# First projection block in plain fp32 from a slot of its own, separate waits for the small inputs, gate steps reordered

### Which function is being tuned?

```python
h  = rmsnorm(x, norm_mix)
z  = h @ w_in                       # columns: qm km vm om, i/f gates (8), qd kd vd, gates gm gd
qk = silu(causal_conv(concat(qm, km), conv_w))
hm = sigmoid(om) * rmsnorm(mlstm(q, k, vm, i + b_i, f + b_f), m_gain)
hd = rmsnorm(diff_attention(qd, kd, vd, lam), d_gain) * (1 - lam_init)
x += (sigmoid(gm + b_gate) * (hm @ w_bm) + sigmoid(gd + b_gate) * (hd @ w_bd)) @ w_out
x += cross_attention(rmsnorm(x, norm_xattn), rmsnorm(mem, norm_mem), wq, wkv, wo)
x += moe_top4_of_32(rmsnorm(x, norm_ffn), w_r, b_r, w_gu, b_gu, w_dn, b_dn)
out = rmsnorm(x, norm_final)
```

### What does the change do?

The first block (qm) is loaded in two halves into ring slot 8, and TensorE multiplies it in one pass of plain fp32 with the unhalved transposed x, `XF`. x arrives in two halves with a semaphore each and is normalised and transposed by half; VectorE alone evacuates it with the gain, and a later step `halve` makes the fp32r halves. The small inputs get four semaphores (norm_mix, the other vectors, the gate weights, the rest). The small inputs of SyncE are issued behind the first block, and the next two blocks behind them with no wait. The upper and lower half of the gate columns (`wif`) are made before the first split. `lambda` moves behind `gates`, and `gates2` behind the first vm block.

```diff
-    normx split split vectors xT split split qm split split lambda gates km gates2 split split vm
+    normx normx vectors xT halve wif split split qm split split gates lambda km split split vm gates2
...
+        XF = mat[8]
...
-        head_row = QD[0:M_HEADS, 0:M_HEADS * P].rearrange("h (j p) -> h j p", p=P)
-        vec_rows = QD[0:NVEC, M_HEADS * P:(M_HEADS + 1) * P]
+        vec_rows = VM[0:NVEC, M_HEADS * P:(M_HEADS + 1) * P]
...
-            eng.wait_ge(split_made, 2 * n + h + 1)
+            eng.wait_ge(split_made, 2 * (n - 1) + h + 1)
+
+        def turn_of(n):
+
+            return (n + 1) // 2
...
-            sp.dma_start(nat(RES), x[0].rearrange("(t p) d -> p t d", p=P)).then_inc(x_in, 16)
+            for t in range(TT):
+                sp.dma_start(nat(RES)[:, t, :], x[0, t * P:(t + 1) * P, :]).then_inc(x_in[t], 16)
...
+            for h in range(2):
+                rows, cols = slice(h * D // 2, (h + 1) * D // 2), slice(h * KC * BLK // 2, (h + 1) * KC * BLK // 2)
+                sp.dma_start(ring[:, FIRST, cols].rearrange("p (k n) -> p k n", n=BLK),
+                             w_in[0][rows, COL["qm"]:COL["qm"] + BLK].rearrange("(k p) n -> p k n", p=P)
+                             ).then_inc(first_in[h], 16)
+            small_inputs()
             for n, (step, k) in enumerate(BLOCKS):
+                if n == 0:
+                    continue
                 w, c = sources[step] if step in sources else (w_in[0], COL[step])
                 c += k * BLK
-                if n == 1:
-                    small_inputs()
-                    sp.wait_ge(small_in, 16 * N_SMALL)
-                if n >= 2:
+                if n >= 3:
                     wait_split(sp, n - 2)
...
-                small(vec_rows[VCOL[name]:VCOL[name] + n, :], src)
-            small(w_if[:, :].rearrange("p (k n) -> p k n", k=KC),
-                  w_in[0][:, IF_COL:IF_COL + 2 * M_HEADS].rearrange("(k p) n -> p k n", p=P))
+                act.dma_start(vec_rows[VCOL[name]:VCOL[name] + n, :], src).then_inc(
+                    gain_in if name == "norm_mix" else vec_in, 16)
+            act.dma_start(w_if[:, :].rearrange("p (k n) -> p k n", k=KC),
+                          w_in[0][:, IF_COL:IF_COL + 2 * M_HEADS].rearrange("(k p) n -> p k n", p=P)).then_inc(w_if_in, 16)
...
-                    act.wait_ge(vec_cols, 1)
+                if step == "wif":
+                    act.wait_ge(w_if_in, 16)
+                    act.wait_ge(consts_done, CONSTS)
                     act.activation(w_if_used[:, 0], w_if[:, :].rearrange("p (c n) -> p c n", n=M_HEADS),
                                    ACT.Copy).then_inc(w_if_hi, 1)
                 elif step == "lambda":
+                    act.wait_ge(vec_cols, 2)
                     act.wait_ge(lam_sum, 2)
                     act.activation(lam_s[:, 2:4], lam_s[:, 0:2], ACT.Exp).then_inc(lam_exp, 1)
                 elif step == "normx":
-                    act.wait_ge(x_in, 16)
-                    root_mean_square(step, k, RES)
+                    act.wait_ge(x_in[k], 16)
+                    root_mean_square(step, k, RES, [k])
+                elif step == "halve":
+                    for h in range(2):
+                        wait_evacuated(act, TILE["xT", 0] + 2 * h + 1)
+                        cols = slice(h * D, (h + 1) * D)
+                        act.activation(XT[0][:, cols], XF[:, cols], ACT.Copy).then_inc(x_hi, 1)
                 elif step == "split":
-                    split(*divmod(k, 2))
+                    split(k // 2 + 1, k % 2)
...
                 if step == "vectors":
-                    dve.wait_ge(small_in, 16 * N_SMALL)
+                    dve.wait_ge(vec_ready, 1)
+                    dve.tensor_copy(vec[:, 0:KC], A[3][:, 0:KC]).then_inc(vec_cols, 1)
+                elif step == "wif":
                     dve.wait_ge(consts_done, CONSTS)
-                    dve.wait_ge(vec_ready, 1)
-
-                    link(dve.tensor_copy(vec[:, :], A[3][:, 0:NVEC]))
-                    v = vec[:, VCOL["diff_gain"]:VCOL["diff_gain"] + 1]
-                    dve.tensor_scalar(v, v, 1.0 - LAM_INIT, None, ALU.mult).then_inc(vec_cols, 1)
                     dve.wait_ge(w_if_hi, 1)
                     dve.tensor_tensor(w_if_used[:, 1], w_if[:, :].rearrange("p (c n) -> p c n", n=M_HEADS),
                                       w_if_used[:, 0].bitcast(f32), ALU.subtract).then_inc(w_if_split, 1)
                 elif step == "lambda":
                     for j in range(2):
                         last = dve.tensor_tensor_reduce(
-                            out=work_t[:, 0:D_DH], in0=lam_row[:, 2 * j * D_DH:(2 * j + 1) * D_DH],
+                            out=lam_row[:, 2 * j * D_DH:(2 * j + 1) * D_DH], in0=lam_row[:, 2 * j * D_DH:(2 * j + 1) * D_DH],
                             in1=lam_row[:, (2 * j + 1) * D_DH:(2 * j + 2) * D_DH], scale=1.0, scalar=0.0,
                             op0=ALU.mult, op1=ALU.add, accum_out=lam_s[:, j:j + 1])
                         last.then_inc(lam_sum, 1)
@@ -971,15 +988,37 @@
                     link(dve.tensor_tensor(lam_s[:, 0:1], lam_s[:, 3:4], lam_s[:, 2:3], ALU.subtract))
                     link(dve.tensor_scalar(neg_lam[:, :], lam_s[:, 0:1], -LAM_INIT, None, ALU.add))
                 elif step == "normx":
-                    normalise(step, k, RES, XN)
+                    normalise(step, k, RES, XN, [k])
+                elif step == "xT":
+                    dve.wait_ge(vec_cols, 1)
+                    gain = vec[:, 0:KC]
+                    for i in range(4):
+                        dve.wait_ge(tile_ready, TILE["xT", 0] + i + 1)
+                        dve.tensor_tensor(fm(XF)[:, 2 * i:2 * i + 2, :], bank[i][:, :].rearrange("p (c t) -> p c t", t=T),
+                                          gain[:, 2 * i:2 * i + 2].unsqueeze(2).to_broadcast([P, 2, T]),
+                                          ALU.mult).then_inc(evac["dve"], 1)
+                elif step == "halve":
+                    wait_evacuated(dve, TILE["xT", 0] + 3)
+                    for h in range(2):
+                        cols = slice(h * D, (h + 1) * D)
+                        dve.wait_ge(x_hi, h + 1)
+                        dve.tensor_tensor(XT[1][:, cols], XF[:, cols], XT[0][:, cols].bitcast(f32),
+                                          ALU.subtract).then_inc(x_halved, 1)
...
                 elif step in ("qm", "km"):
+                    if step == "qm":
+                        dve.wait_ge(vec_ready, 2)
+                        link(dve.tensor_copy(vec[:, KC:NVEC], A[3][:, KC:NVEC]))
+                        v = vec[:, VCOL["diff_gain"]:VCOL["diff_gain"] + 1]
+                        dve.tensor_scalar(v, v, 1.0 - LAM_INIT, None, ALU.mult).then_inc(vec_cols, 1)
+                        dve.wait_ge(vec_cols, 2)
                     convolve(step)
                 elif step == "gates":
+                    dve.wait_ge(small_in, 16 * N_SMALL)
...
-            keep_warm(12)
-            pe.wait_ge(consts_done, CONSTS)
-            pe.wait_ge(small_in, 16 * N_SMALL)
+            keep_warm(6)
+            pe.wait_ge(consts_done, 2)
+            pe.wait_ge(gain_in, 16)
+            pe.transpose(A[3][:, 0:KC], vec_rows[0:KC, :], ident[0:KC, 0:KC]).then_inc(vec_ready, 1)
+            keep_warm(6)
...
+            def whole_block():
+
+                w = ring[:, FIRST, :].rearrange("p (k n) -> p k n", n=BLK)
+                for i in range(2):
+                    n = TILE["qm", 0] + i
+                    wait_evacuated(pe, n - 4)
+                    for j in range(2):
+                        c = (2 * i + j) * P
+                        for kk in range(KC):
+                            if i + j == 0 and kk % 2 == 0:
+                                wait_evacuated(pe, TILE["xT", 0] + kk // 2)
+                            if i + j == 0 and kk % 4 == 0:
+                                pe.wait_ge(first_in[kk // 4], 16)
+                            last = pe.matmul(bank[n % 4][:, j * T:(j + 1) * T], w[:, kk, c:c + P], fm(XF)[:, kk, :],
+                                             start=kk == 0, stop=kk == KC - 1)
+                    last.then_inc(tile_ready, 1)
...
+                if b == 0:
+                    whole_block()
+                    return
+                if job == "xT":
+                    pe.wait_ge(x_halved, 2)
+                    job = None
...
+                if step == "xT":
+                    for t in range(TT):
+                        pe.wait_ge(norm_done, NORM_SQ["normx", t] + 1)
+                        for c in range(KC):
+                            q = 2 * (c % 2) + t
+                            last = pe.transpose(bank[c // 2][:, q * P:(q + 1) * P], nat(XN)[:, t, c * P:(c + 1) * P],
+                                                ident[:, :])
+                            if t == 1 and c % 2:
+                                last.then_inc(tile_ready, 1)
```

(44 more changed lines are left out.)

### What did one profiled run look like?

How to read it: one execution, slowest core, us unless ns; L and a number is a source line. 1 busy time by engine, 2 the same in 40 slices (tenths; PEclk the granted TensorE clock), 3 DMA queues, 4 the chain that set the end, 5 groups by cost and what they waited for, 6 DMA issues and landing times.

```text
span 1379.1 us, 16859 instructions
## 1 busy us (share of the span) xinstructions
PE 1317.1 (96%) x6898; PEld 695.4 (50%) x6898; DVE 419.0 (30%) x774; ACT 359.6 (26%) x561; POOL 26.9 (2%) x66
## 2 busy tenths in 40 slices
PE   8899999999999999999999999999999999999995
PEld 7799989999888333333333333333333332333331
DVE  5744565666533111211121112111121111211112
ACT  4556556764533111111111112111111111111111
POOL 1000000000010000000000000000000000000000
PEclk9899999999999999999999999999999999999998
DMA  8253544544668799999999999999999999999994
GB/s 271 75 184 126 180 150 146 186 162 159 223 248 347 313 427 430 426 427 428 428 430 428 429 429 428 429 429 428 428 429 428 430 428 429 429 428 429 428 427 183
DMA packets 63183, 470.96 MB, mean 341 GB/s; under 512 B 6565, under 2 KB 6782, under 8 KB 38558
## 3 DMA queue, kind: packets, MB, share of 16 engines
q1 hardware_dynamic: 61692, 469.54, 82.7%
q0 software_dynamic: 240, 0.66, 0.2%
q10 hardware_dynamic: 1202, 0.08, 0.1%
HBM read 469.21 MB, written 1.05 MB: 341 GB/s over the span
## 4 chain that ended last, share of the span: by engine, by line
PE 67%; DMA 26%; DVE 3%; ACT 2%; issue 1%; SPq 0%; ACTq 0%; DVEq 0%
DMA ring<-in_w_gu 26%; PE bank L1214 21%; PE bank L1481 19%; PE bank L1511 12%; PE bank L1425 3%; PE bank L1442 2%; PE bank L1347 1%; PE bank L1434 1%; PE bank L1249 1%; PE bank L1502 1%; PE bank L1473 1%; DVE halves L811 1%; PE bank L1494 1%; ACT halves L572 1%; DMA b_r<-in_b_router 1%
## 5 line engine op out<-in xcount | busy, mean ns | idle before, releaser
L1481 PE MATMUL bank<-ring,mat 128*64 128x512 f32 x2048 | 462.1, 599 | 25.0 <-DMA ring<-in_w_gu 25.0
L1481 PEld LDWEIGHTS bank<-ring,mat 128*64 128x64 f32 x2048 | 138.9, 137 | 327.9 <-issue 269.0
L1214 PE MATMUL bank<-hi,halves 128*128 128x256 f32 x1280 | 234.9, 284 | 2.6 <-DVE lo L835 1.7
L1511 PE MATMUL bank<-ring,work_t 128*64 128x512 f32 x1024 | 226.8, 595 | 0.0
L759 ACT ACTIVATE work<-work 128x512 f32<-128x512 f32 x32 | 20.1, 629 | 719.2 <-DVE work L1128 719.2
L1214 PEld LDWEIGHTS bank<-hi,halves 128*128 128x128 f32 x1280 | 201.1, 192 | 3.6 <-DVE lo L835 2.3
L1214 PE MATMUL bank<-lo,halves 128*128 128x256 f32 x640 | 181.0, 283 | 0.0
L1128 DVE TENSOR_SCALAR work<-bank 128x512 f32<-128x512 f32 x32 | 22.1, 692 | 460.3 <-PE bank L1481 460.3
L811 DVE TENSOR_TENSOR halves<-raw,halves 128x2048 fp32r<-128x2048 f32 x56 | 126.3, 2289 | 58.0 <-ACT halves L572 58.0
L1511 PEld LDWEIGHTS bank<-ring,work_t 128*64 128x64 f32 x1024 | 71.6, 137 | 131.8 <-issue 129.3
L1214 PEld LDWEIGHTS bank<-lo,halves 128*128 128x128 f32 x640 | 122.7, 192 | 0.1
(11 more groups left out here) (243 smaller groups left out, 876.1 us busy)
## 6 DMA issues: line engine op xcount, KB each, us to landing
ring<-in_w_gu SPq DMA_DIRECT2D x128, 2048.0 KB, 39.7
ring<-in_w_dn SPq DMA_DIRECT2D x64, 2048.0 KB, 40.3
raw<-in_w_in SPq DMA_DIRECT2D x16, 2048.0 KB, 7.8
raw<-in_wkv_x SPq DMA_DIRECT2D x4, 2048.0 KB, 8.7
raw<-in_w_branch_m SPq DMA_DIRECT2D x2, 2048.0 KB, 7.8
raw<-in_w_branch_d SPq DMA_DIRECT2D x2, 2048.0 KB, 8.6
raw<-in_w_out SPq DMA_DIRECT2D x2, 2048.0 KB, 7.8
raw<-in_wq_x SPq DMA_DIRECT2D x2, 2048.0 KB, 8.7
```

The source lines that it names most:

```text
L1214: last = pe.matmul(out, still(a, kk), moving(b, kk), start=kk + a + b == 0, stop=kk == KC - 1 and a == 1)
L1481: last = pe.matmul(dst[half * CAP:(half + 1) * CAP, :], xg[:, 2 * j + k, :], ring[:, slots[j], c:c + HALF], start=False, stop=j + k == 4, ...
L1511: last = pe.matmul(tbank[half * CAP:(half + 1) * CAP, :], work_t[:, c * P + h * CAP:c * P + (h + 1) * CAP], ring[:, slots[4 + h], c * D + ...
```

### How long did it take before?

| what | value |
|---|---|
| time, median of 3 runs | 1381.4 us (1381.07 to 1382.49) |
| the profiled execution, its own time / its span | 1380.9 us / 1379.1 us |
| busy share: TensorE / VectorE / ScalarE | 96% / 30% / 26% |
| TensorE busy, 200 to 300 us and 300 to 400 us | 97.55 and 98.50 us of 100 |
| DMA busy share, 20 to 40 / 40 to 60 / 440 to 1379 us | 0.63 / 0.30 / 0.98 |
| granted TensorE clock, 10 to 20 / 40 to 60 / 60 to 80 us | 0.66 / 0.81 / 0.93 |
| chain that ended last | PE 67%, DMA 26%, DVE 3%, ACT 2% |
| a block of w_in, from issue to landing | median 7.8 us |

### What did the forecast say?

ScalarE and VectorE were taken to limit the front, their chain starting at km's landing. The second vm block 7.8 us earlier, less 1 us for the clock, gave 6.8 us: 1374.6 us, range 1371.0 to 1379.0.

### What happened to the run time?

New time over old: 0.9976, so close to no change.

The changed kernel takes 1378.3 us (median of 12 runs, 1376.8 to 1381.2) against 1382.1 us for the kernel before (median of 12, 1380.5 to 1383.1): ratio 0.9976, 95% interval 0.9967 to 0.9985. The medians are 3.9 us apart; the ratio gives 3.3 us, between 2.1 and 4.6. Forecast were 6.8.

A forecast was written before the change was run, and what follows sets the result against it.

The forecast's parts named there:

- TensorE alone would gain 12 us: Front: first block ends 6.5 us earlier and the 5.32 us wait for gate rows fills; about 12 us, not all reached.
- The chain: ScalarE and VectorE, from km's split to the second vm block's last split: starts about 2.7 us earlier, nothing shorter.
- the start of the second vm block: On TensorE: first half of its weights split at about 63.6 us, where the block started at 71.4 before; 7.8 us.
- TensorE's sum: TensorE taken alone at the front: gain about 12 us, less 1 for gate columns now waited for without cover.
- the clock: TensorE's clock falls in the new wait and the stretch after it runs slower: 1 us taken off the gain.
- The fp32 passes: First block on TensorE: 32 plain fp32 matmuls take at most 15.1 us, 3.5 more than the three fp32r passes.
- The prediction's way to the other side: km and vm share engines, km lands at 22 us, two waits lower the clock, fp32 costs 3.5: 1384 us; slower 0.03.
- Handing on to the end: After the front: loads limit from 440 us but are released by finished projection blocks, so the front's gain arrives whole.

### Why was the prediction right in direction and wrong in size?

- **What the gain comes from.** The main cause of the gain (3.9 us by the medians, 3.3 by the ratio) is that the weights of the second projection block, km, land earlier, because SyncE no longer waits for its small inputs before it issues their load (at 10.4 us instead of 13.9). With that one wait put back, and the early fp32 block and all the rest kept, the kernel took 1382.2 us, ratio to the kernel before 1.0001 (0.9991 to 1.0011). With km issued ahead of the small inputs, its split began 2.13 us earlier and the second vm block ended 2.10 us earlier.
- **What it needed besides.** Two things are read from the traces, and no run takes them back. Before, ScalarE worked on the upper half of x right up to the split of km at 22.18 us, and km had landed 0.5 us before that; so its split was held by ScalarE already, and an earlier landing alone should have brought nothing. And the second half of the qm convolution waited for TensorE's first block, done at 33.2 us; after the change it runs at 30.8, 2.4 us earlier than that block would have allowed. The earlier transposes and the first block without a split cleared both.
- **What the early first block is worth by itself: nothing.** TensorE starts it 10.3 us earlier, and that turns into a wait of 11.5 us ahead of the mLSTM scores. With 4.3 us of filler matmuls put in front of the first block, which then ended at 29.6 us, the time stayed at 1378.3 us and the wait shrank to 7.1 us. The prediction said that TensorE alone would gain 12 us and that ScalarE and VectorE wouldn't let it; that step was right.
- **The chain.** The prediction named it: split of km, qm convolution, split of vm, gates, km convolution, split of the second vm block, started by km's landing and about 2.7 us earlier, with nothing in it shorter. Measured, km was issued 0.8 us sooner than forecast (10.4 for 11.2) but took 9.3 us to land instead of 7.8, and its split started 2.4 us earlier (19.78 for 22.18). And the chain to the last split did get shorter, from 39.98 to 39.03 us: the copies of the gate rows no longer stand ahead of that split on ScalarE. In the two kernels that put them back ahead of it the chain is 40.05 and 40.04 us. The first half of the split was forecast for 63.6 us and came at about 63.0 (60.74 plus half of 4.49); that these lie so close is in part luck, as the misses went both ways.
- **The step that failed: the start of the second vm block.** The prediction took the moment at which the first half of the block's weights is split, 63.6 us, for the start of the block. It started at 66.28 us. In front of it on TensorE stand the scores, which need the copies of the gate columns, and on ScalarE these now stand behind both halves of the split and two evacuations. The prediction had put 1 us for this wait into TensorE's sum and none into that of the chain. Against the forecast the start came 2.7 us late. With the copies moved ahead of the split the block started at 63.65 us; 0.6 us of that is that run's earlier km, so the order on ScalarE cost 2.1 us.
- **The term that was mis-sized: the clock.** 1 us was taken off for it. In the wait of 11.5 us the granted clock falls to its lower level (0.50 from 57 to 69.9 us); the scores take 1.62 us instead of 0.89 with the wait filled, and the block 13.10 instead of 10.93, 2.9 us together. With the wait filled by matmuls the block ended 2.8 us earlier.
- **The sum.** The block starts 71.36 - 66.28 = 5.08 us earlier (7.8 forecast), less 2.19 for the slower block (1 forecast), which makes 2.89 us at the block's end, and the same 2.89 us are there at the router's logits 358 us later. That fits the ratio of the times, 3.3 us with an interval from 2.1 to 4.6. The range from 1371.0 to 1379.0 us held the measured median, but the forecast gain of 6.8 us lies clear of the interval.
- **The fp32 passes** took 14.05 us for the block (15.1 at most forecast) against 11.6 for the three fp32r passes, and they lie in TensorE's wait. The prediction's way to the other side had km and vm share the load engines and km land at 22 us. It landed at 19.75 us, but some of this is there: with the wait put back, and vm issued directly behind km, km took 8.9 us to land where it took 7.8 before.
- **Handing on to the end** came as forecast from 80 to 438 us. In the two traces compared, 0.9 us of the 2.9 are left at VectorE's last instructions, as the lower clock at the router fell on other work, and the end of the span, with the last store, took 1.3 us longer than before. The times of 12 runs each show a gain of about 3 us at the end.

### What carries over to other kernels?

When an engine is 96% busy over the whole kernel, look at the opening stages by themselves: here it was the engine of the sum and not of the front, and work taken off its front became a wait. Find the chain that ended last up to the end of the front, and ask of each part of a change whether it moves the first link of that chain or only clears the way for it; here the issue of one load moved it, and the rest is worth nothing without that. When an engine walks a fixed list of steps, a small copy that releases another engine belongs ahead of the large work that doesn't, and a new wait on TensorE is to be counted with the slow matmuls behind it, a quarter of the wait here (2.8 us for 11.5).

### What did the runs show of the hardware?

- Issuing the small inputs held SyncE from 2.81 to 10.4 us; two of them alone took 1.82 us (b_if, gathered with a stride) and 3.67 us (b_router, broadcast to 128 partitions). The load of km behind them is issued that much later; issued 7.6 us earlier, ahead of them, it landed 2.1 us earlier, behind the loads already under way.
- The same kernel's span goes with the mean clock that it is granted, over some 4 us (1375.0 us at 0.992, 1379.5 us at 0.986). The place of one such dip differs between traces in work that no variant touches: the router's 32 logits matmuls took 3.51 us before the change, 5.14 after it, and 3.51 with the wait filled. The chain from the split of km to that of the second vm block took 39.03 or 39.04 us in the changed kernel and in the four variants that left ScalarE's order alone, and 40.04 or 40.05 in the two that put the copies ahead of the last split.
